# One place in GpSimd's order: when a group's keys are multiplied by their norm vector

**Profile.** One profiled execution on the slowest core, in us unless ns is written; L12 is line 12 of the kernel. 1 busy time (PEld: TensorE's weight loads), 2 busy tenths in 40 slices (PEclk: granted clock), 3 DMA queues, 4 the chain that ended last, 5 costly groups with the idle time before them and its releaser, 6 DMA issues.

```text
span 3208.9 us, 70513 instructions; the slowest of 8 cores (3193.8 to 3208.9 us)
## 1 busy us (share of the span) xinstructions
PE 2920.5 (91%) x22592; PEld 1187.8 (37%) x22592; DVE 1628.5 (51%) x2759; ACT 2304.7 (72%) x2718; POOL 229.6 (7%) x164
## 2 busy tenths in 40 slices
PE   3787888888888888888999999999999999999999
PEld 2454434444444444444222222222222234444444
DVE  2689823333323332332677777777777776222212
ACT  2466678888888888888999999999999953211211
POOL 5455400000000000000000000000000000000000
PEclk7899999999999999999999999999999999999999
DMA  9777522333332222223411200200010046413212
GB/s 227 181 222 217 166 82 55 78 60 76 68 75 55 54 65 55 72 62 64 90 18 25 64 11 15 63 19 11 15 64 17 13 146 216 158 64 111 76 40 92
DMA packets 184689, 261.55 MB, mean 82 GB/s; under 512 B 75248, under 2 KB 125552, under 8 KB 180496
## 3 DMA queue, kind: packets, MB, share of 16 engines
q1 hardware_dynamic: 155408, 193.60, 20.9%
q0 software_dynamic: 28928, 63.44, 9.4%
HBM read 223.97 MB, written 84.93 MB: 96 GB/s over the span
## 4 chain that ended last, share of the span: by engine, by line
PE 65%; ACT 14%; issue 10%; DVE 4%; DMA 3%; POOL 1%; ACTq 1%; SPq 0%; DVEq 0%; POOLq 0%
ACT p_sb L991 13%; PE ps L876 9%; PE ps L949 8%; PE ps L916 8%; PE ps L872 7%; PE ps L950 5%; PE ps L1493 5%; PE ps L1476 5%; PE ps L1478 5%; PE ps L944 3%; PE ps L440 2%; PE ps L965 2%; DMA Wg<-w_g 1%; PE ps L1274 1%; POOL xg L279 1%
## 5 line engine op out<-in xcount | busy, mean ns | idle before, releaser
L991 ACT ACTIVATE p_sb<-ps 128x1024 bf16<-128x1024 f32 x2048 | 1937.8, 1027 | 235.9 <-PE ps L872 155.7
L1132 DVE TENSOR_TENSOR accL<-accL,p_sb 128x512 f32<-128x512 f32 x1008 | 697.2, 692 | 242.9 <-ACT p_sb L991 219.7
L872 PE MATMUL ps<-U,kTs 64*64 64x512 bf16 x4096 | 418.6, 395 | 103.9 <-ACT p_sb L991 98.7
L944 PE MATMUL ps<-p_sb,Vs 64*64 64x512 bf16 x4096 | 410.5, 381 | 12.5 <-DVE o_f L1117 12.1
L876 PE MATMUL ps<-U,kTs 64*128 64x512 bf16 x1024 | 388.4, 379 | 21.8 <-ACT p_sb L991 14.6
L949 PE MATMUL ps<-p_sb,Vs 128*128 128x512 bf16 x1024 | 399.8, 390 | 1.6 <-DVE o_f L1117 1.2
L877 PE MATMUL ps<-U,kTs 64*128 64x512 bf16 x1024 | 396.0, 387 | 0.0
L950 PE MATMUL ps<-p_sb,Vs 128*128 128x512 bf16 x1024 | 389.1, 380 | 0.0
L872 PEld LDWEIGHTS ps<-U,kTs 64*64 64x64 bf16 x4096 | 136.3, 104 | 389.4 <-issue 359.1
L916 PE MATMUL ps<-U,jxT 128*128 128x256 bf16 x2048 | 273.4, 278 | 7.5 <-DVE U L1068 3.2
L876 PEld LDWEIGHTS ps<-U,kTs 64*128 64x128 bf16 x1024 | 94.5, 92 | 428.7 <-issue 428.7
(11 more groups left out here) (164 smaller groups left out, 2781.6 us busy)
## 6 DMA issues: line engine op xcount, KB each, us to landing
xt<-x_all SPq DMA_DIRECT2D x64, 512.0 KB, 5.4
jxT<-xT_scr SPq DMA_DIRECT2D x64, 256.0 KB, 2.8
r_f<-r_scr SPq DMA_DIRECT2D x32, 512.0 KB, 4.4
xT_scr<-xT SPq DMA_DIRECT2D x48, 256.0 KB, 5.6
Wgs<-wgate_scr POOLq DMA_DIRECT2D x10, 1024.0 KB, 5.2
Wus<-wup_scr POOLq DMA_DIRECT2D x10, 1024.0 KB, 7.4
g_scr<-gst SPq DMA_DIRECT2D x32, 256.0 KB, 2.7
vB_scr<-U SPq DMA_DIRECT2D x16, 512.0 KB, 3.4
```

Of the source, the lines that this page charges most:

```text
L872: ins = pe.matmul(Sg[k0:k0 + 64, 512 * mp:512 * mp + 512], lhsT=kTs[sl][r0:r0 + 64, t * 128 + k0:t * 128 + k0 + 64], rhs=qT_all[r0:r0 + 64 ...
L944: ins = pe.matmul(O_ap[o0:o0 + 64, 512 * mp:512 * mp + 512], lhsT=V3[r0:r0 + 64, t, 65 * mp:65 * mp + 64], rhs=P[r0:r0 + 64, 512 * mp:512 ...
L991: act.activation(out=p_sb[g % NPB][:], in_=Sb[g % 2][:], func=AF.Exp, scale=0.125).then_inc(a.p, 1)
L1132: dve.tensor_tensor(out=acc[:], in0=acc[:], in1=P[:, 0:512], op=ALU.add).then_inc(a.acc, 1)
```

**Timings so far.**

- median of the runs: 3210.66 us
- profiled execution, its own time: 3209.92 us
- its span on the slowest core (core 3): 3208.9 us
- spans of all cores: 3193.8 to 3208.9 us
- PE busy: 2920.5 us (91%)
- ACT busy: 2304.7 us (72%)
- DVE busy: 1628.5 us (51%)
- POOL busy: 229.6 us (7%), nearly all in the first 400 us

**Task.**

```python
h = rms_norm(x, norm_mix)
z = h @ w_in                       # aq, ak, av, bq, bk, bv, ga, gb
aq = apply_rope(rms_norm(aq, q_norm_a), ang_axial)
ak = apply_rope(rms_norm(ak, k_norm_a), ang_axial)      # 2 key heads of 64
oa = gqa_attention(aq, ak, av)
ob = diff_attention(rope(bq), rope(bk), bv, lam)
y = sigmoid(ga) * (oa @ w_proj_a) + sigmoid(gb) * (ob @ w_proj_b)
x = x + y @ w_out
x = x + (silu(h2 @ w_gate) * (h2 @ w_up)) @ w_down       # h2 = rms_norm(x, norm_ffn)
return rms_norm(x, norm_final)
```

**Patch.** GpSimd's multiplication of group g's keys moves from its iteration 4g+5 to iteration 4g+6, so that `xg` of tile 4g+6 now stands ahead of it. All waits and operations stay the same.

```diff
-                if 5 <= it < NT + 4 and it % 4 == 1:
+                if 6 <= it < NT + 4 and it % 4 == 2:
                     g = it // 4 - 1
                     if g == 0:
                         pool.wait_ge(c.loaded, 32)
                     pool.wait_ge(k.zA, 4 * (g + 1))
                     if g >= 1:
                         pool.wait_ge(k.u2, g)
                     pool.tensor_tensor(out=heads(k_kg...), in0=heads(k_zA[g % 2]...),
                                        in1=bc_mid(gk_b, 8), op=ALU.mult).then_inc(k.kg, 1)
```

**Estimate beforehand.** The prediction saw no saturated engine in the front, the first 400 us or so, only engines coupled by waits. Half of TensorE's 29.9 us wait, about 15 us, off 3210.7 gave 3195 us, range 3175 to 3208.

**Effect.** The kernel now needs 0.62% less time.

The changed kernel takes 3191.05 us against 3209.23 us: the ratio is 0.9938, with a 95% interval of 0.9921 to 0.9956. Repeated beside the experiments it was 0.9907 (0.9884 to 0.9930). The profile after is that of the repetition: its span is 3183.4 us on core 3, the slowest, as in the profile before.

What follows compares the result with a forecast made beforehand.

Steps and rivals of the forecast that it cites:

- The xg would run in GpSimd's idle time: Front of the kernel: next tile's xg fills GpSimd's stop ahead of kg; kg's reader, some ten microseconds later, should not notice.
- Of the 29.9 us half would come back: Front: TensorE's 29.9 us of waits for xg, 13 times, go away; half, about 15 us, taken as gain.
- VectorE lost only 0.56 us a group: VectorE's wait before its xT copy in one group, about 7 us over 13 groups; meanwhile it was held in qpostA.
- the chain from 219.6 to 233 us: Waits in one group's timeline, said to lie mostly on TensorE; an earlier start should return more than 7 us.
- The way to slower: Front: earlier xg stretches undisturbed VectorE additions by up to 2 us a group; some 3224 us; slower by over 0.2%: 0.08.
- the 13 us net that was feared: In the slower case, stretched VectorE additions outweigh the returned stall by about 1 us net in 13 groups, some 3224 us.
- Half of the wait is lost to VectorE: Front: not all of TensorE's 29.9 us is gain, as the next xg still runs beside VectorE's qpostA; half counted.

**Why the prediction was right, and what it left out.**

The kernel became faster because GpSimd's `xg` of a tile no longer stands behind `kg`, the keys' multiplication that waits for a late input, so that TensorE no longer waits for it: those waits went from 29.9 us to 1.6, the front stage became 21.1 us shorter on core 3, the slowest of both profiles, and the time fell from 3209.23 to 3191.05 us. Two runs divide this up. With the old order kept and twelve spare matmuls of TensorE put into its wait, the kernel became 8.0 us faster though `xg` came as late as before: this much the waits had cost through TensorE's clock. With the new order, but GpSimd made to wait for the same late input already ahead of that `xg`, so that its idle time was again unused, TensorE's waits for `xg` on core 3 were 13.9 us against 29.0 over the same stretch, none longer than 1.1 us where they had been up to 3.5, and on cores 0 to 3 the front stage kept 17.0 of the 19.9 us gained. (That kernel's time, 3208.89 us against 3211.86, hides this: its slowest cores had run part of the front stage at a granted clock of 0.81.)

- *The xg would run in GpSimd's idle time, and kg would start no later for its reader.* It came so: GpSimd's stops are still there, 108.5 us where they were 144.5, and no reader of `kg` is shown waiting. But the gain hardly hangs on the idle time, as the 17.0 of 19.9 us without it show; it was enough that `kg` went out of the way.
- *Of the 29.9 us half would come back, about 15 us, 3195 us in all.* The direction and the range held; the term was too small, 18.2 us in the first comparison and 26.1 us in a second. The half was a guess, so that it came near is in part luck. What it was meant to cover beyond VectorE's waits was not named, and the clock is the piece of it that a run shows. In a group of the kernel before, TensorE stood idle for 3.5 us, and then its granted clock was 0.50, the lower of its two levels, 1.2 in place of 2.4 GHz, for some 3.4 us; between 125 and 390 us 15.4 us of clock were missing, in the changed kernel 3.7. With the spare matmuls in the old order the missing clock fell to 5.1 us and the time by 8.0 us, in two runs. The Trainium skill, "TensorE: Matmul & The Clock Gate", Part 1, says that the clock is set by how busy the engine has lately been; these runs agree.
- *VectorE lost only 0.56 us a group, some 7 us in all; the chain from 219.6 to 233 us lies on TensorE, so an earlier start returns more.* The conclusion is right, the 7 us were one group taken for all: over the stage VectorE's waits for its transposed tiles were 12.6 us, and all went; the spare matmuls in the old order alone took 7.5 us of them away. The chain was read as work alone: from 220.5 to 223.9 us it ran at the low clock. VectorE's wait for ScalarE, which the prediction did not name, fell from 23.0 to 13.9 us.
- *The way to slower: the earlier xg holds VectorE operations that were undisturbed.* It happened, and was paid back. Four operations of VectorE can be held: `qpostA`, `qpostB` and `uq` of the queries and the keys' last product. `qpostB` went from 17.7 to 34.9 us, but `qpostA` from 46.2 to 36.4 and the keys' product from 20.8 to 16.9: with `uq` unchanged, 3.5 us more in sum, not the 13 us net that was feared. A `qpostA` that was held beside an `xg` ended at 219.90 us, 0.55 us after it. The Trainium skill, "SBUF — State Buffer", Who interferes with whom, gives a reason: a VectorE instruction with two inputs in SBUF contends with a GpSimd instruction that reads SBUF, because its second input comes through an interface that the two engines share. The trace agrees: `uq`, of the same size, takes 0.69 us where GpSimd is idle, `qpostA` 2.83 us beside an `xg` of 2.79.
- *Half of the wait is lost to VectorE.* VectorE is indeed what is left: TensorE's waits for VectorE's `xT` copies went from 14.5 us in 13 waits to 31.0 us in 26, and with `xg` cut to half its columns the changed kernel took 3156.16 us, 29.6 us less. That the share is a half is not shown.

Shown by runs of their own are the clock's 8 us, and that moving `kg` behind the `xg` makes most of the gain with or without the idle time. The other 13.5 us of the front stage on core 3 (21.1 less 7.6) are only read from the trace: VectorE's remaining waits for TensorE (5.1 us), its wait for ScalarE (9.0 us) and its four operations (3.2 us the other way) make 10.9 of them; no run changed only one of these. Why `kg` yet another tile later gave a further 7.2 us (3178.52 us) is likewise read from the trace: VectorE's wait for ScalarE halved to 7.0 us and the four operations took 3.1 us less. Of the 4.4 us by which the stages behind the front also differ in the two profiles, 2.4 lie between the first and the last scores of the attention, and from the end of the front stage to 1560 us 17.1 us of granted clock were missing before and 9.7 after; why, and where the rest comes from, stays open.

**What to carry to other kernels.**

An engine that runs its program in order should not have an operation that waits for a late input ahead of one that another engine needs soon: move it behind work that is ready. Here that was enough even with the engine's idle time left unused. A wait of TensorE is not only priced by its length: look at the granted clock in the microseconds behind it. And where GpSimd and VectorE work side by side, add up VectorE's waits and its held operations over the whole stage, since a shift of GpSimd's work moves the holding from one operation to another. Where the time is that of the slowest core, look at every core's granted clock before a loss is put down to an edit: one run here seemed to lose nearly all of the gain, and its cores with an equal clock had kept most of it.

**What the runs showed of the hardware.**

A VectorE operation can be held over more than one GpSimd operation. In the changed kernel a `qpostB` took 5.09 us, from one `xg` through the next (its timeline):

```profile
215.47 4.66 POOL L279 TENSOR_TENSOR xg<-xt,vec_b 128x1024 bf16<-128x1024 f32 x2
215.59 5.09 DVE L636 TENSOR_TENSOR qpostB<-t,t 128x512 bf16<-128x512 f32 x1 [0.17 <-DVE t L621]
```

and with the idle time left unused a `qpostA` took 6.87 us, through `kg` and two `xg`, though by the trace it had begun at 206.40 us, 0.10 us ahead of that `kg`. At other times an operation got in between two `xg`: in the changed kernel the `qpostA` that began at 209.43 ended at 212.27, during the second of the two that ran from 208.93 to 214.49. What decides it these runs do not show.
